# Holding every second weight block of the last feed-forward in one product of 128 columns

## The diff under test

`still` gets a switch, `whole`, with which a block is held in all 128 columns by one product. It is set for every second block of the up products (by `f`, so 8 products in a row are whole) and of the down products of all groups but the last (by `n`, so whole blocks and halved ones alternate).

```diff
-        def still(pe, bank, at, w, xs, first, last):
+        def still(pe, bank, at, w, xs, first, last, whole=False):
 
             n = xs.shape[-1]
+            if whole:
+                return pe.matmul(ps[:, bank, at * n:(at + 1) * n], w, xs, start=first, stop=last)
             for h in range(2):
                 mm = pe.matmul(ps[OWN * h:OWN * h + OWN, bank, at * n:(at + 1) * n], w[:, OWN * h:OWN * h + OWN], xs,
                                start=first, stop=last)
...
                     mm = still(pe, (2 if j else 4) + g % 2, f, slab(t)[:, k, f * P:(f + 1) * P], xo[:, k, :], k == 0,
-                               k == DC - 1)
+                               k == DC - 1, whole=f % 2)
...
-                        mm = still(pe, n // HALF, n % HALF, w[:, k, n * P:(n + 1) * P], xs[:, k, :], False, False)
+                        mm = still(pe, n // HALF, n % HALF, w[:, k, n * P:(n + 1) * P], xs[:, k, :], False, False,
+                                   whole=n % 2)
```

## The program it belongs to

```python
def conv_ffn(xn, buf, w_up, conv_w, conv_b, w_down):   # w_up 1024 x 6144, w_down 3072 x 1024
    gu = xn @ w_up
    g, u = gu[..., :D_FF], gu[..., D_FF:]
    gc, new_buf = causal_dwconv(g, buf, conv_w, conv_b)
    return (jax.nn.silu(gc) * u) @ w_down, new_buf
```

## Where the time went without the edit

| | before |
|---|---|
| time, median of 3 runs | 1009.39 us (1006.47 to 1012.02) |
| the profiled execution, its own time | 1018.87 us |
| its span on the slowest core (core 5) | 1017.1 us |
| spans of the eight cores | 995.0 to 1017.1 us |
| PE busy, share of the span | 957.6 us, 94% |
| DVE, ACT, POOL busy | 53%, 38%, 36% |
| L2588 (`still`) in the chain that ended last | 8% |
| L2588, largest group of matmuls, 128*64 | 53.1 us |

### One profiled run, no edit

One profiled execution on the slowest core, in us unless ns is written; L12 is line 12 of the kernel. 1 busy time (PEld: TensorE's weight loads), 2 busy tenths in 40 slices (PEclk: granted clock), 3 DMA queues, 4 the chain that ended last, 5 costly groups with the idle time before them and its releaser, 6 DMA issues.

```text
span 1017.1 us, 21092 instructions; the slowest of 8 cores (995.0 to 1017.1 us)
## 1 busy us (share of the span) xinstructions
PE 957.6 (94%) x8924; PEld 889.0 (87%) x8924; DVE 538.7 (53%) x1096; ACT 382.3 (38%) x733; POOL 363.5 (36%) x299
## 2 busy tenths in 40 slices
PE   8998999898999999999999999999999999887678
PEld 7978876565998999999999999999999999457678
DVE  5167767776354336586217674146762478841122
ACT  5254646665553333222122221212223468820011
POOL 2532545400543174344444344443435733300000
PEclk9999999999888787899999999999999999998889
DMA  7351321100001132444323333233332660899970
GB/s 206 68 86 42 104 62 48 31 1 2 1 1 43 54 99 84 130 150 126 114 84 96 92 86 101 84 102 86 90 98 84 168 206 1 270 319 318 316 274 19
DMA packets 142179, 110.46 MB, mean 109 GB/s; under 512 B 21510, under 2 KB 120526, under 8 KB 142071
## 3 DMA queue, kind: packets, MB, share of 16 engines
q1 hardware_dynamic: 140484, 105.63, 35.2%
q0 software_dynamic: 1280, 2.36, 0.8%
q10 hardware_dynamic: 320, 1.11, 0.4%
HBM read 108.58 MB, written 0.51 MB: 107 GB/s over the span
## 4 chain that ended last, share of the span: by engine, by line
PE 80%; DVE 9%; ACT 5%; issue 5%; DMA 0%; POOL 0%; DVEq 0%; ACTq 0%; POOLq 0%
PE ps L264 18%; PE ps L267 17%; PE ps L265 17%; PE ps L2588 8%; PE ps L1140 2%; PE ps L296 2%; PE ps L1374 2%; PE ps L1376 2%; PE ps L1375 2%; PE ps L1167 2%; PE ps L1156 1%; DVE cols L1244 1%; PE ps L1404 1%; DVE arena L2290 1%; DVE arena L925 1%
## 5 line engine op out<-in xcount | busy, mean ns | idle before, releaser
L264 PE MATMUL ps<-split,whi 128*128 128x260 f32 x1600 | 456.3, 289 | 12.7 <-DVE wlo L258 4.2
L265 PE MATMUL ps<-split,whi 128*128 128x260 f32 x1600 | 452.0, 286 | 0.0
L267 PE MATMUL ps<-split,wlo 128*128 128x260 f32 x1600 | 433.0, 286 | 0.0
L264 PEld LDWEIGHTS ps<-split,whi 128*128 128x128 f32 x1600 | 309.8, 194 | 16.1 <-issue 8.2
L258 POOL TENSOR_TENSOR wlo<-raw,whi 128x1024 fp32r<-128x1024 f32 x92 | 223.3, 2427 | 267.2 <-ACT whi L233 267.2
L265 PEld LDWEIGHTS ps<-split,whi 128*128 128x128 f32 x1600 | 310.0, 194 | 0.2
L267 PEld LDWEIGHTS ps<-split,wlo 128*128 128x128 f32 x1600 | 298.7, 194 | 0.0
L233 ACT CAST whi<-raw 128x1024 fp32r<-128x1024 f32 x98 | 102.2, 1043 | 177.1 <-DMA raw<-in_ffn_w_up 117.6
L371 DVE TENSOR_TENSOR xT<-xT,ps 128x520 f32<-128x520 f32 x24 | 16.7, 696 | 99.5 <-PE ps L267 99.5
L2588 PE MATMUL ps<-arena 128*64 128x74 f32 (+1 forms) x1408 | 53.1, 239 | 13.6 <-issue 12.9
L2588 PEld LDWEIGHTS ps<-arena 128*64 128x64 f32 x1408 | 51.2, 147 | 15.3 <-issue 15.2
(11 more groups left out here) (400 smaller groups left out, 1524.2 us busy)
## 6 DMA issues: line engine op xcount, KB each, us to landing
raw<-in_ffn_w_up SPq DMA_DIRECT2D x48, 512.0 KB, 4.2
arena<-in_ffn_w_up SPq DMA_DIRECT2D x7, 2048.0 KB, 23.8
raw<-in_ffn_w_down SPq DMA_DIRECT2D x24, 512.0 KB, 3.7
arena<-in_ffn_w_down SPq DMA_DIRECT2D x4, 2048.0 KB, 24.2
raw<-in_attn_w_o SPq DMA_DIRECT2D x8, 512.0 KB, 4.1
raw<-in_rec_w_in SPq DMA_DIRECT2D x8, 512.0 KB, 5.8
raw<-in_ffn_w_up SPq DMA_DIRECT2D x2, 2048.0 KB, 24.3
raw<-in_attn_w_down SPq DMA_DIRECT2D x6, 512.0 KB, 9.1
```

Of the source, the lines that this page charges most:

```text
L264: pe.matmul(o, wh, a, start=first, stop=False)
L265: pe.matmul(o, wh, b, start=False, stop=False)
L267: mm = pe.matmul(o, wl, a, start=False, stop=last)
```

## Expected

Weight transfer was taken to bound the last feed-forward until about 985 us, TensorE after it. Whole blocks +8 us, switches up to 5 more, clock giving back 1 to 2: predicted 1018.5 us, range 1009 to 1026.

## Timing with the edit

Run time went up by 3.5%.

The changed kernel takes 1.0354 times the time of the one before, with a 95% interval of 1.0299 to 1.0409: about 36 us more. Executions in which one die ran at a lower clock are left out of every ratio here; of the four of the changed kernel two remain, 1045.49 and 1050.11 us. The profiled execution took 1045.49 us, its span on the slowest core (now core 7) is 1043.7 us, and the eight cores span 1023.2 to 1043.7 us.

What follows compares the result with a forecast made beforehand.

Steps and rivals of the forecast that it cites:

- The price of a whole block: Last five slabs before the final one: a whole block costs at least 0.23 us, a halved one 0.13; 80 x 0.10 = +8 us.
- The forecast's rival: Loads hidden under the 74 columns: a whole block costs about 0.12 us, kernel ends at about 1008.5 us; no own chance given.
- The price of a switch: Alternating down blocks: if part of the 0.44 us span seen around one whole block returns at each switch, up to 5 us more.
- The step that failed worst: Last feed-forward until about 985 us: bound by weight transfer, so longer slabs mostly fit into waits; only five later slabs count.
- The clock: Before 985 us, where the clock is 0.83: less idle time may keep it up, giving back 1 to 2 us.

## Looking back

### Why the prediction was wrong

Forecast was slower, 1018.5 us with a range of 1009 to 1026; it was slower by 3.5%, with 1045.49 and 1050.11 us, outside the range. Most numbers here are of the stretch from the first to the last matmul record of `still`, which took 111 us before and 142 us with the change, medians of the eight cores.

**The cause of the loss is the alternation of halved and whole blocks in the down products.** With the same whole blocks, but the four halved ones of each k ahead of the four whole ones, the kernel took 0.9982 times the time of the one before (0.9962 to 1.0001) where the changed one takes 1.0354. Of the 27 us that this takes off the stretch, 18 are the work of switching and some 9 the low clock that comes with the alternation. Whole blocks in the down products alone gave 1.0305; in the up products alone, where eight of a kind follow each other, 0.9935.

- **The price of a whole block** was forecast as at least 0.23 us against 0.13 for a halved one. This holds, nearly to the digit: with all blocks whole it measured 0.223 us, and a halved one took 0.13. The load of 128 columns sets it, 0.112 us for each of the two records; with the halves of one side in a row a load of 64 columns took 0.054 us, and so a block 0.215. By the Trainium skill, page "TensorE: Matmul & The Clock Gate", section LDWEIGHTS, a load takes the number of columns over 1.2 in ns, 107 and 53 ns for the two; the traces agree, with 112 and 54. Halved blocks are fast because the loads of the two sides overlap when the sides take turns: four loads of 0.054 us fit into 0.13 us. The forecast's rival, that the load would hide under 74 columns, is refuted by the same 0.112 us.
- **The price of a switch was mis-sized.** It was put at up to 5 us in all, for the 32 whole blocks of two down slabs, 0.16 us each. It measured 0.25 to 0.31 us for each pair of switches, from groups of 1, 4 and 8 blocks (0.65, 1.69 and 3.13 us). The changed kernel has 16 pairs in each of five down slabs and 2 in each of twelve up slabs, 104 in all; sorting removes 60 of them, and a down slab falls from 10.4 to 6.8 us, 18 us over five. The Trainium skill, page "TensorEngine Tiling (Array Packing)", section Key Properties, has this rule: a change of tiling mode, and not of the tile alone, drains the engine. The traces agree, at about 0.28 us for the way there and back, while turns between the two 64-column sides cost nothing that can be seen.
- **The step that failed worst: that the feed-forward was bound by the transfer of its weights until 985 us, so that longer slabs would fit into the waits and only the last five before the final one would count.** The waits were not for weights. In the kernel before, on core 5, the 12th of the 18 slabs landed at 949.0 us; TensorE reached it at 978.72 us, behind a wait. The waits came 256 instructions apart, or twice or three times as many where the blocks had fewer instructions, and then also in the middle of a slab. All 83 waits of over 0.7 us, on eight cores, ended 1.1 to 1.6 us after a packet of 16,384 bytes of instructions had landed. And with four useless transfers behind the last slab, waits of 2 to 3 us came into a stretch that had been free of them. That is TensorE waiting for its instructions while transfers fill the DMA engines, at about 7 us for 256 of them; what holds their packets back is open. Under the Trainium skill, page "Runtime: NRT & Kernel Launch", section Instruction fetch mechanics, instructions come in blocks of 256 over a DMA queue of the sequencer's own; the traces agree on the 256, but where the page holds the crossing to be mostly hidden, it cost 1 to 3 us here, and the measurement decides.
- **So what the change added counted in all 17 slabs, and the waits were what it gave back.** Worked out from the rows: 17 slabs at 4.13 us and 6.3 us for the rest (the 127.7 us of the run with all blocks whole, less 17 slabs at 7.14) would have been 77 us, and the stretch took 111; the other 34 us were waits (21 to 27 us on each core) and the low clock around them (half of the time at the low level, 5 to 10 us a core). The whole blocks add 272 x 0.093 = 25 us and the 44 pairs of switches that sorting leaves add 12, which brings 77 to 114, and 115 was measured with the blocks sorted, where no wait is left. The alternation adds 18. That makes 133; the changed kernel took 142.
- **The clock was forecast to give back 1 to 2 us; it took more.** The changed kernel against the sorted one is 27.4 us, of which 18 are switches; the other 9 go with the clock. The kernel before had lost 8.5 us to it itself (half of the time at the low level, median of the cores) and the changed kernel 11, so against each other the clock took 2.5 us on the median core; on the core that lost most it was 20.5 against 10.2, and the slowest core is the metric. The clock fell to 0.50 inside alternating slabs on the slowest core, where the stretch took 150.8 us, and less on the fastest, 137.1 us. With the blocks sorted or all whole, it was 1.00 throughout on all eight cores, and they differed by 0.3 us or less. That it falls with the alternation is shown; why it does on one core more than on another is open.
- **Whole blocks in the up products alone made the kernel faster**, 0.9935 (0.9901 to 0.997), which no step of the forecast allowed for: 192 instructions a slab instead of 256 remove most waits (1.2 to 3.4 us a core are left of 21 to 27) and with them the low clock, worth more than the 2.1 us that each slab costs. It can't simply be added to the loss of the down products: the stretch took 111 us before, 105.5 with the up products alone, 137.9 with the down products alone and 142.3 with both. Beside the alternating down blocks few waits are left to give back (7 to 11 us a core), and there the whole up blocks cost 4.4 us more.

### What to carry to other kernels

Keep products of one width together: price each change between 64- and 128-column weights at about 0.28 us there and back, so that it pays only over long runs, and halved blocks of few columns are best as turns between the two sides. Before calling a wait a wait for data, count the instructions between two of them and look up when the data landed: the waits every 256 instructions while the DMA engines were full were for instructions here, and fewer instructions helped even though they computed no faster. An engine that is "busy" without a gap can still lose its clock; read the granted clock of each stretch beside it.

### What was not expected of the hardware

- In the kernel before, instruction packets of 16,384 bytes reached the core every 6.0 to 8.7 us while the weights were transferred and every 3.4 to 4.9 us behind that, though each packet took about 0.95 us in both.
- Under full transfers (DMA share 0.98 to 1.01, some 315 GB/s) TensorE received 256 instructions about every 7 us, whether they held 4.3 or 6.9 us of work; without transfers it used 256 in 4.13 us and never waited.
- A float32 record of 128 weight columns costs 0.112 us with 74 columns of tokens, and 0.114 us with 16. One side of 64 columns by itself costs 0.054 us a record; with the sides taking turns it is 0.032 us.
- The granted clock fell to 0.50 in stretches that the profile shows as busy for 10.00 of 10 us.
